# Layer 1's modulation units 1 to 5: one ring place, later on TensorE, and an earlier expert load

**Profiler page.** How to read it: one execution, slowest core, us unless ns; L and a number is a source line. 1 busy time by engine, 2 the same in 40 slices (tenths; PEclk the granted TensorE clock), 3 DMA queues, 4 the chain that set the end, 5 groups by cost and what they waited for, 6 DMA issues and landing times.

```text
span 1064.6 us, 13801 instructions
## 1 busy us (share of the span) xinstructions
PE 839.2 (79%) x4921; PEld 444.2 (42%) x4922; DVE 329.9 (31%) x803; ACT 166.1 (16%) x354; POOL 157.7 (15%) x243
## 2 busy tenths in 40 slices
PE   3899999988977968978778846997599778787740
PEld 2556565654464323323323335664433333233310
DVE  3014554554853111111011138247411111110117
ACT  1122222232011010111111112110111111111110
POOL 1032030311102020111111111001102111111100
PEclk9999999999966989989899986999599999998975
DMA  9993652295397485999999879463669999999831
GB/s 337 365 351 121 216 180 98 83 405 177 100 384 289 197 345 231 419 420 421 420 419 402 335 295 390 177 252 141 263 252 420 420 419 421 419 413 420 341 117 76
DMA packets 90178, 318.11 MB, mean 299 GB/s; under 512 B 13086, under 2 KB 26110, under 8 KB 65560
## 3 DMA queue, kind: packets, MB, share of 16 engines
q1 hardware_dynamic: 70016, 274.60, 65.2%
q0 software_dynamic: 13312, 22.16, 5.9%
q10 hardware_dynamic: 6808, 20.79, 5.1%
HBM read 315.81 MB, written 26.80 MB: 322 GB/s over the span
## 4 chain that ended last, share of the span: by engine, by line
PE 46%; DMA 38%; DVE 7%; issue 4%; SPq 2%; ACT 2%; POOL 1%; POOLq 0%; ACTq 0%; DVEq 0%
DMA ring<-in_w_expert_up 24%; PE psum L908 15%; PE psum L791 8%; DMA ring<-in_w_ada 7%; PE psum L737 7%; PE psum L930 3%; PE psum L686 3%; DMA y_scratch<-arena,sidx 2%; DMA arena<-h_scratch,gidx 2%; DMA arena<-y_scratch 1%; PE psum L763 1%; PE psum L895 1%; SPq L365 1%; PE psum L1078 1%; PE psum L820 1%
## 5 line engine op out<-in xcount | busy, mean ns | idle before, releaser
L908 PE MATMUL psum<-ring,arena 128*64 128x512 f32 x1088 | 269.0, 651 | 56.0 <-DMA ring<-in_w_expert_up 52.0
L908 PEld LDWEIGHTS psum<-ring,arena 128*64 128x64 f32 x1088 | 95.5, 149 | 225.7 <-issue 223.4
L930 PE MATMUL psum<-ring,arena 128*64 128x512 f32 x544 | 124.2, 597 | 31.2 <-DVE arena L1653 29.8
L1649 DVE TENSOR_TENSOR arena<-arena,psum 128x256 f32<-128x256 f32 x34 | 14.3, 421 | 314.0 <-ACT arena L1202 314.0
L791 PE MATMUL psum<-ring,hT 128*128 128x384 f32 x288 | 97.9, 494 | 0.0
L686 PE MATMUL psum<-ring,silu 128*32 128x128 f32 x1536 | 57.7, 313 | 28.3 <-DMA ring<-in_w_ada 27.9
L930 PEld LDWEIGHTS psum<-ring,arena 128*64 128x64 f32 x544 | 39.7, 136 | 92.3 <-issue 76.8
L737 PE MATMUL psum<-ring,hT 128*128 128x512 f32 x160 | 69.5, 594 | 1.1 <-ACT hT L1275 0.7
L791 PEld LDWEIGHTS psum<-ring,hT 128*128 128x128 f32 x288 | 54.3, 194 | 34.9 <-issue 1.4
L686 PEld LDWEIGHTS psum<-ring,silu 128*32 128x32 f32 x1536 | 49.9, 127 | 37.4 <-DMA ring<-in_w_ada 18.5
L1659 DVE COPY arena<-psum 128x512 f32<-128x512 f32 x34 | 23.5, 692 | 132.7 <-PE psum L930 132.7
(11 more groups left out here) (176 smaller groups left out, 797.5 us busy)
## 6 DMA issues: line engine op xcount, KB each, us to landing
ring<-in_w_expert_gate SPq DMA_DIRECT2D x64, 1024.0 KB
ring<-in_w_expert_up SPq DMA_DIRECT2D x64, 1024.0 KB
ring<-in_w_expert_down SPq DMA_DIRECT2D x64, 1024.0 KB
ring<-in_w_ada SPq DMA_DIRECT2D x24, 2048.0 KB, 15.2
ring<-in_w_qkv SPq DMA_DIRECT2D x9, 1024.0 KB, 12.5
arena<-m_scratch POOLq DMA_DIRECT2D x12, 512.0 KB, 7.4
h_scratch<-h ACTq DMA_DIRECT2D x6, 1024.0 KB, 10.1
arena<-y_scratch ACTq DMA_DIRECT2D x6, 1024.0 KB, 8.0
```

The source lines that it names most:

```text
L908: last = pe.matmul(bank[b][64 * e:64 * e + 64, :].rearrange("p (g n) -> p g n", g=2), mem.GT[b][:, c, 64 * e:64 * e + 64], w, start=(c == ...
L930: last = pe.matmul(bank[5 + half][64 * e:64 * e + 64, :], mem.actT[b][:, f, 64 * e:64 * e + 64], w[:, f, 512 * half:512 * half + 512], sta ...
```

**Timings so far.**

| what | value |
|---|---|
| time, median of 3 runs | 1066.34 us (1063.49 to 1066.41) |
| time of the profiled execution | 1066.41 us |
| its span in the trace | 1064.6 us |
| TensorE matmul busy | 839.2 us (79%) |
| TensorE weight load busy | 444.2 us (42%) |
| VectorE busy | 329.9 us (31%) |
| ScalarE busy | 166.1 us (16%) |
| GpSimd busy | 157.7 us (15%) |
| chain that ended last | TensorE 46%, DMA 38%, VectorE 7% |
| HBM traffic over the span | 322 GB/s |

**Task.**

```python
sh_a, sc_a, g_a, sh_f, sc_f, g_f = _ada(c, w_ada[i], b_ada[i])   # silu(c) @ w_ada + b_ada, split in 6
h = _modulate(x, sh_a, sc_a)
out = attention(h) if i == 0 else fourier(h)                     # each with an output projection
x = _post_norm(x, g_a * out, ln_gain[i, 0], ln_bias[i, 0])
h = _modulate(x, sh_f, sc_f)
x = _post_norm(x, g_f * _hier_moe(h, ...), ln_gain[i, 1], ln_bias[i, 1])
```

**Modification.** Unit (1, 1) leaves the attention loop. Unit (1, 0) is computed after step 4 of the loop's last round instead of step 1; in that round the projection of a head's context rows comes after the product with the values and the turn of the next head. Unit (1, 1) is computed after the first half of tile 1's projection, once VectorE has read the context tile's projection from that bank; unit (1, 2) and the turn of tile 0 come before the last half of tile 2's projection, unit (1, 3) right after it. Units (1, 0) to (1, 5) all lie in place A2, so each load waits for the unit before; expert 2, which takes A0 and half of A1, is loaded right after the projection, ahead of units (1, 4) and (1, 5). On GpSimd the first `head_root` comes after the store of the layer's rows and the issue of two broadcasts. VectorE adds unit (1, 1) to its bias after the routing.

```diff
--- before.py
+++ after.py
@@ -50,8 +50,8 @@
 
 ADA_ORDER = [(0, u) for u in (0, 2, 1, 3, *range(4, ADA_UNITS))] + [(1, u) for u in range(ADA_UNITS)]
 ADA_AT = {unit: n + 1 for n, unit in enumerate(ADA_ORDER)}
-BETWEEN = {1: [(0, 4), (0, 5), (0, 6)], 2: [(0, 7), (0, 8), (0, 9)], 3: [(0, 10), (0, 11)], 4: [(1, 0), (1, 1)]}
-SPOTS = {1: (1, 3, 5), 2: (1, 3, 5), 3: (1, 4), 4: (1, 4)}
+BETWEEN = {1: [(0, 4), (0, 5), (0, 6)], 2: [(0, 7), (0, 8), (0, 9)], 3: [(0, 10), (0, 11)], 4: [(1, 0)]}
+SPOTS = {3: (1, 3, 5), 2: (1, 4), 1: (4,)}
 
 
 PLACES = {"Q0": 0, "Q1": 24, "A0": 48, "A1": 64, "A2": 80, "B0": 0, "B1": 16, "B2": 32}
@@ -59,7 +59,7 @@
 PLACE.update({("ada", 0, u): place for u, place in ((0, "A0"), (2, "A1"), (1, "A2"), (3, "A0"))})
 PLACE.update({("ada", 0, u): ("A1", "A2", "A0")[(u - 4) % 3] for u in range(4, ADA_UNITS)})
 PLACE.update({("out", 0, 0): "A0", ("out", 0, 1): "A1"})
-PLACE.update({("ada", 1, u): place for u, place in enumerate(("A2", "A2", "A2", "A0", "A1", "A2"))})
+PLACE.update({("ada", 1, u): "A2" for u in range(6)})
 PLACE.update({("ada", 1, 6): "B0", ("ada", 1, 7): "B1", ("ada", 1, 8): "B2", ("out", 1, 0): "A0", ("out", 1, 1): "A1",
               ("ada", 1, 9): "A2", ("ada", 1, 10): "B0", ("ada", 1, 11): "B1"})
 LANDED, _sum = {}, {}
@@ -338,10 +338,10 @@
             if l == 0:
                 at = [(3, 0), (3, 0), (4, 0), (3, 1)][u] if u < 4 else (3, 3)
             else:
-                at = [(4, 0), (4, 0), (1, 1), (1, 2), (1, 3), (7, 0), (2, 0), (7, 0), (3, 0), (2, 0), (7, 0), (2, 0)][u]
+                at = [(4, 0), (1, 1), (1, 2), (1, 3), (7, 0), (6, 0), (2, 0), (7, 0), (3, 0), (2, 0), (7, 0), (2, 0)][u]
             return bank[at[0]][:, P * at[1]:P * at[1] + P]
 
-        ADA_AFTER = {(0, 1): (0, 2), (0, 3): (0, 1), (1, 1): (1, 0), (1, 9): (1, 6), (1, 10): (1, 7), (1, 11): (1, 9)}
+        ADA_AFTER = {(0, 1): (0, 2), (0, 3): (0, 1), (1, 9): (1, 6), (1, 10): (1, 7), (1, 11): (1, 9)}
         ADA_AFTER.update({(0, u): (0, u - 1) for u in range(4, ADA_UNITS)})
 
         def turn_in(part, j):
@@ -421,16 +421,14 @@
             for e in range(2):
                 sp.wait_ge(qkv_ps, 18 + 6 * e)
                 load_expert(0, e)
-            for u in (1, 2):
+            for u in range(1, 4):
                 after_ada(1, u - 1)
                 load("ada", 1, u)
             sp.wait_ge(proj_ps, 6)
-            for u in (3, 4):
+            load_expert(0, 2)
+            for u in (4, 5):
+                after_ada(1, u - 1)
                 load("ada", 1, u)
-            after_ada(1, 2)
-            load("ada", 1, 5)
-            after_ada(1, 4)
-            load_expert(0, 2)
             after_ada(1, 5)
             load_expert(0, 3)
             for l in range(2):
@@ -599,11 +597,10 @@
                 spread(mem.lnscale[:, :], l, 4, i, lnscale_in)
                 spread(mem.lnshift, l, 3, i, lnshift_in)
 
-            head_root()
             store_m(0, 4, ADA_UNITS, ADA_AT[0, 11])
             pool.wait_ge(router_ready, 4)
             norm_rows(0, 0)
-            for _ in range(2):
+            for _ in range(3):
                 head_root()
             pool.wait_ge(pv_ps, STEPS)
             for i in range(2):
@@ -797,7 +794,7 @@
                 buf = mem.qkv[w % 2]
                 pe.wait_ge(rope_done, w + 1)
                 pe.wait_ge(qkv_sb, 6 * w + 6)
-                pe.wait_ge(ada_done, (4, 5, 7, 8, 10, 11, 12, 13)[head])
+                pe.wait_ge(ada_done, (4, 5, 7, 8, 10, 11, 12, 12)[head])
                 if head == 7:
                     pe.wait_ge(head_sb, 3)
                 if head >= 1:
@@ -856,7 +853,7 @@
 
             pe.wait_ge(ctx_in, 32)
             for u in range(1, 5):
-                spots = SPOTS[u]
+                spots = SPOTS[len(BETWEEN[u])]
                 for s in range(6):
                     g = 6 * (u - 1) + s
                     if s % 3 == 0:
@@ -870,12 +867,12 @@
                         qkv_group(u, s)
                     if s in spots:
                         ada(*BETWEEN[u][spots.index(s)])
-                    if u == 4 and s >= 1:
-                        project_head(s - 1)
                     if g >= 1:
                         pv(g - 1)
                     if u == 4:
                         turn_head(s)
+                        if s >= 1:
+                            project_head(s - 1)
             pd_transposes(STEPS - 1)
             turn_head(6)
             project_head(5)
@@ -966,23 +963,28 @@
 
             def mixer_to_experts(l):
 
-                project(l, 1, (2, 3))
-                project(l, 2, (6, 7))
+                project(l, 1, (2, 3), (0,))
+                if l == 0:
+                    pe.wait_ge(proj_used, 2)
+                    ada(1, 1)
+                project(l, 1, (2, 3), (1,))
+                project(l, 2, (6, 7), (0,))
                 pe.wait_ge(norm_ready, 6 * l + 4)
-                pe.wait_ge(proj_used, 6 * l + 2)
                 turn(0, (4, 5), strided=True)
                 if l == 0:
                     ada(1, 2)
+                project(l, 2, (6, 7), (1,))
+                if l == 0:
+                    ada(1, 3)
                 pe.wait_ge(norm_ready, 6 * l + 5)
                 wait_turn(pe, TURN_ROUTE[l], 0)
                 turn(1, (4, 5), strided=True)
                 if l == 0:
                     pe.wait_ge(router_ready, 4)
+                pe.wait_ge(proj_used, 6 * l + 2)
                 router(l, 0)
                 wait_turn(pe, TURN_ROUTE[l], 1)
                 router(l, 1)
-                if l == 0:
-                    ada(1, 3)
                 pe.wait_ge(norm_ready, 6 * l + 6)
                 turn(2, (4, 5), strided=True)
                 wait_turn(pe, TURN_ROUTE[l], 2)
@@ -1636,7 +1638,7 @@
                 link(V.tensor_reduce(mem.words_f[:, :], mem.further.rearrange("p (h n) -> p h n", h=2), AX, ALU.add))
                 V.tensor_copy(mem.words[:, :], mem.words_f[:, :]).then_inc(words_done, 1)
                 if l == 0:
-                    for u in range(2, 6):
+                    for u in range(1, 6):
                         ada_add(1, u)
 
             def gt_evict(S, n, b):
```

**After the run.** New time over old: 1.0059, so slower.

The changed kernel takes 1071.22 us (median, 1067.76 to 1074.55), the kernel before 1065.63 us in the same comparison (1059.13 to 1068.06). The ratio is 1.0059 with a 95% interval of 1.0045 to 1.0074: slower by some 6 us (0.0059 x 1065.63 = 6.3; the interval gives 4.8 to 7.9). The profiled execution of the changed kernel took 1068.85 us and has a span of 1067.0 us. It is one execution, 2.4 us under the median, and the one of the kernel before is 0.8 us above its own (1066.41 us); so the traces show where time goes, and what a change is worth in all is taken from the medians.

A forecast was written before the change was run, and what follows sets the result against it. TensorE was taken to bound the loop's last round, then tile 2's normalising on VectorE mixed with TensorE's weight waits. 5 to 6 us earlier, less about 1 us for loads, gave 1066.3 - 4.5 = 1061.8 us, range 1056.5 to 1067.5.

The forecast's parts named there:

- the later loads: Units (1, 4) and (1, 5), whose loads follow expert 2's 3 MB and each other: about 1 us taken back.
- The change takes 6.2 us out of the loop: Last attention round: TensorE saves 2.79 us waiting for unit (1, 1)'s weights and 3.43 us computing it.
- The insertion: Between the projection's halves: unit (1, 1), tile 0's turn and unit (1, 2) add an estimated 5 us.
- its repayment: Projection ends about 1 us earlier; unit (1, 3) runs during tile 2's normalising; logits, routing, first gather 5 to 6 us earlier.
- the 4.5 us: Gain at the experts' start, after about 1 us taken back for late loads, expected to reach the kernel's end.
- what follows moves with the experts' start: After the experts start at 331.35, a chain of products and slot refills shifts with them, carrying 4.5 us through.
- The feared way: Units' loads wait for each other in one place; experts start up to 7 us late, 1073 us; slower overall given 0.16.

**Why the prediction was wrong.**

**The main cause was left out of the sum.** The prediction gave 1061.8 us, 4.5 us faster, with a range up to 1067.5; measured were 1071.22 us. Its sum has terms for unit (1, 1), for the work put between the projection's halves and for the later loads, and none for the move on GpSimd. That move puts the root of head 5's variance, which VectorE needs to normalise that head, behind two stores of 16 KB and the wait for their landing. In the changed kernel GpSimd waited 6.57 us there, VectorE 5.67 us for the root, TensorE 6.53 us for the softmax behind it. (Positions below are counted from the first scores of the loop's last round.) With the root alone put ahead of the store again, the kernel took 1065.25 us against 1071.22, at a ratio of 0.9991 (0.9976 to 1.0007) to the kernel before: with this order alone put back, the loss is gone. The kernel before with only this order changed took 1067.97 us against 1065.69. So the late root costs 2.3 us there, where TensorE would have waited 2.79 us for weights in the same stretch anyway, and 6 us in the loop from which the change had removed that wait: the projection began 3.7 us later by the late root in the kernel before, and 7.1 us later in the changed one.

The chain is one of queues: GpSimd takes its work in program order, and a small operation that VectorE needs soon stood behind a wait that nobody needed soon. The Trainium skill, page "PSUM — Partial Sum Buffer", section "Engine vs sequencer instructions", says that the queues of ScalarE, VectorE and GpSimd are strictly first in, first out. The trace agrees: the variance was there at 224.95 us, and GpSimd began the root at 229.69, after the store's wait and two issues.

Two stores of 16 KB look too small to matter. They kept GpSimd waiting 5.81 us in the kernel before and 6.57 us in the changed one, while weight loads kept the DMA engines at a mean busy share of 1.01 and moved 414 to 418 GB/s (223 to 234 us). The bytes alone do not set it: in layer 1 of the kernel before, two stores of 4 KB kept GpSimd waiting 5.59 us at a share of 1.01 (742.3 to 749.1 us), and two of 8 KB only 3.80 us at a share of 0.47 (665.4 to 670.4 us). The Trainium skill, page "DMA: Bandwidth & Descriptors", section "Anatomy of one DMA — SWDGE (gpsimd) path", fits to one such transfer 2.0 us, mostly the receipt of the write, plus the bytes at 436 GB/s; by that each of the two stores is an estimated 2.04 us. The measurement decides: on loaded engines they took 6.6 us from issue to landing (median of the two), about three times as long.

With the idle time the clock fell for a while. The engines by stretches (stretch us, length, busy us and count of PE, PEld, DVE, ACT, POOL, then granted clock, DMA share, GB/s), in the changed kernel:

```profile
223.00:234.00 11.00, 3.71 (x14) 1.70 (x14) 3.52 (x14) 2.27 (x9) 2.05 (x3) 0.83 1.01 418
234.00:242.00 8.00, 7.39 (x25) 4.60 (x26) 4.25 (x15) 2.46 (x7) 0.00 (x0) 0.60 0.30 120
```

and in the kernel before:

```profile
223.00:234.00 11.00, 9.87 (x100) 5.89 (x98) 6.47 (x24) 4.57 (x17) 2.91 (x5) 1.00 1.01 414
234.00:242.00 8.00, 5.79 (x32) 3.63 (x32) 4.77 (x19) 2.82 (x9) 1.25 (x2) 1.00 1.03 391
```

Behind 6.53 us of idleness the granted clock was 0.60 from 234 to 242 us, where the kernel before had 1.00; the group of scores at the stall's end took 1.65 us at the lower level (1.2 GHz), and 0.92 us elsewhere at the upper (2.4 GHz). It took 1.65 us too in the two other kernels with the root behind the store (idle 6.35 and 5.40 us), and 0.92 us in the two with the root put back (idle 1.86 and 1.85 us).

**"The change takes 6.2 us out of the loop" was too much even without the stall.** The 6.2 us were the wait and the computing of unit (1, 1). With the root put back, the projection begins 39.24 us after the last round's first scores, against 42.03 before: 2.8 us earlier. The prediction had no term for the move of unit (1, 0) either. That unit, moved from step 1 to step 4, had filled the time in which TensorE waits for head 5's root; without it the wait behind that root is 1.86 us instead of 0.40, and the last of the context products ran at the lower clock, 3.68 us instead of 1.98. These two, 3.2 us, are nearly all of the difference. The second of them does not follow from the edit alone: with the root put back and expert 2 loaded later, the same loop ran that product in 1.98 us and began the projection 37.58 us after the first scores, 4.45 us earlier than before.

**The insertion was sized right, its repayment was not.** Two units and a turn among the projection's halves were put at 5 us; they took 4.9 (1.95 + 1.04 + 1.95 in the trace of the changed kernel). So with the root put back the projection ended 2.3 us later than before, not 1 us earlier (71.95 against 69.66). The normalising of tile 2 took the 10.9 us that the prediction had given it, and running unit (1, 3) during it did work: with the root put back, the turn of tile 2 (its transposition on TensorE) came 1.00 us behind the end of the normalising (305.80 to 306.80), in the kernel before 3.61 us (303.18 to 306.79), so the turn was 1.5 us earlier, counted from the same point. But then the logits of tile 2 ran at the lower clock, 3.60 us at a granted clock of 0.50 instead of 1.95 at 1.00, and TensorE waited 4.83 us for the weights of unit (1, 4), which ended 8.5 us behind the logits, where it had ended 5.8 us behind them; the first expert work came 1.7 us later than before (111.52 against 109.86). The first 32 expert products made that up at once: they took 7.09 us at a granted clock of 1.00 instead of 9.76 at 0.72. At the fourth group of down products, the last products of an expert, the kernel was 0.8 us ahead of the one before (165.10 against 165.87 from the same point), and in the times it was level: of the 4.5 us nothing arrived that stands clear of the noise. That what follows moves with the experts' start did not hold in the changed kernel either: 6.9 us of lateness at the first expert work were 3.9 us at that fourth group.

**The feared way was not the main cause, but a part of it came.** The prediction held that a chain of late loads through one place could start the experts up to 7 us late and give 1073 us. The changed kernel came out close to that: its experts began 6.7 us later than before (338.03 against 331.35), and it took 1071.22 us. With the root put back and the chain of loads kept, though, the kernel was level with the one before, so that nearness is chance: most of the lateness was the stall. What the chain cost shows in unit (1, 4). With the root put back its load was issued only when unit (1, 3) was through, at 301.56 us (at 291.59 in the kernel before), and took 16.34 us. With expert 2 loaded behind units (1, 4) and (1, 5) it took 14.51 us; so of the 2.7 us by which that unit ended further behind the logits, an estimated 1.8 us, the difference of the two, are expert 2's place in the queue. The prediction had about 1 us for all of this.

On the whole, loading expert 2 first is a gain: with its load behind units (1, 4) and (1, 5) the kernel took 1076.95 us against 1071.22, and with the root put back 1068.09 against 1065.25, since the 3 MB then met the first gather, which took 9.32 us instead of 4.32 in the first pair.

**Open.** No run moved unit (1, 0) back alone, or gave units (1, 1) to (1, 5) their old places, so what these two cost is read from traces and not shown by a run. How much of the stall reaches the end is open too: by the medians it is 2.3 us in the kernel before and 6.0 in the changed one, while at the fourth group of down products the late root has cost 3.7 us and 4.6 us in the traces of one execution each.

**What to carry to other kernels.**

In a diff, give each engine's queue its own term, also the engine that is 15% busy: for every operation that moves behind a wait, look up when its input is ready, how long after that the wait ends, and who stands behind the result. A wait that an idle engine takes is free only while nobody needs that engine, and a change that removes other work from the same stretch takes away what would have hidden it. When a large load can go before or behind a latency-bound gather, look at what the gather meets in flight, not only at the order of the units that wait.

**What the runs showed of the hardware.**

Two stores of 16 KB kept GpSimd waiting 6.57 us while weight loads filled the DMA engines (share 1.01); two of 4 KB kept it 5.59 us at the same share, and two of 8 KB 3.80 us at a share of 0.47. An indirect gather on the path took 9.32 us among loads (share 1.02) instead of 4.32 (share 0.40). Moving the issue of a 3 MB load from about 300 to 326 us cost 5.7 us of the whole time in that way, without a byte more being moved.
